# Masking attention scores with extra matmuls instead of memsets in a fused encoder step

### What does this kernel compute?

```python
k_chunk = jnp.arange(T) // CHUNK                # T = 256, CHUNK = 64

def one(args):                                  # Q_BLOCK = 128 queries
    q_blk, i = args
    q_chunk = (i * Q_BLOCK + jnp.arange(Q_BLOCK)) // CHUNK
    mask = k_chunk[None, :] <= q_chunk[:, None]
    return diff_attend(q_blk, k, v, lam, mask)

def diff_attend(q, k, v, lam, mask):
    s = jnp.einsum('bqhmd,bkhmd->bhmqk', q, k) * (A_DH ** -0.5)   # m: two maps
    if mask is not None:
        s = jnp.where(mask, s, -jnp.inf)
    p = jax.nn.softmax(s, axis=-1)
    a = p[:, :, 0] - lam * p[:, :, 1]
    return jnp.einsum('bhqk,bkhe->bqhe', a, v)
```

### Which lines change?

The two memsets that wrote -1e30 over the keys that lie ahead go. Each score matmul is cut in two: the keys up to the last 64 of the block, and the last 64. Onto the latter a one-row matmul is accumulated, of a constant row `mq` (-1e30 for the first 64 queries of the block, 0 for the others; the row is part of the constants before as well) with a row of ones. The generator yields once more for each of the two query blocks, so its last piece, which raises `scores_done`, comes after the tile's eighth group rather than after its sixth. The counts of VectorE's step semaphore follow.

```diff
--- before.py
+++ after.py
@@ -855,7 +855,7 @@
                 tb = dve.snap(l * TILES + j * MIX_N)
                 rb = dve.snap(l * RESULTS + j * MIX_N)
                 v = dve.snap(l * MIX_IT + j + 1)
-                st = Steps(dve, dve_mix, v * 23 - 23, 23)
+                st = Steps(dve, dve_mix, v * 19 - 19, 19)
 
                 def at(per, k):
                     return v * per + (k - per)
@@ -881,11 +881,6 @@
 
                 def negmax(h):
                     dve.wait_ge(scores_done, at(2, h + 1))
-                    for m in range(2):
-
-                        ahead = X[4 + m][0:CH, 0:512].rearrange("p (a b) -> p a b", b=P)[:, 1:3, CH:P]
-                        st.put(nc.vector.memset(ahead, -1e30))
-                    st.wait()
                     for m in range(2):
                         nc.vector.tensor_reduce(mx[:, m:m + 1], X[4 + m][:, 2 * P:3 * P], AX.X, ALU.max)
                         nc.vector.tensor_reduce(mx[:, 2 + m:3 + m], X[4 + m][:, 0:2 * P], AX.X, ALU.max)
@@ -1183,6 +1178,7 @@
 
 
                     q, k, kc = qr[:, h, :], kr[:, h, :], kcT[:, h, :]
+                    mq = cst[0:1, K_MQ:K_MQ + P]
                     yield
                     yield
                     if h == 0:
@@ -1197,7 +1193,13 @@
                     for at0, q0, nk in ((0, P, 2 * P), (2 * P, 0, P)):
                         for m in range(2):
                             r = slice(m * DH, (m + 1) * DH)
-                            mm(X[4 + m][:, at0:at0 + nk], q[r, q0:q0 + P], k[r, 0:nk], start=True, stop=True)
+                            mm(X[4 + m][:, at0:at0 + nk - CH], q[r, q0:q0 + P], k[r, 0:nk - CH], start=True, stop=True)
+                        yield
+                        for m in range(2):
+                            r = slice(m * DH, (m + 1) * DH)
+                            mm(X[4 + m][:, at0 + nk - CH:at0 + nk], q[r, q0:q0 + P], k[r, nk - CH:nk], start=True, stop=False)
+                        for m in range(2):
+                            mm(X[4 + m][:, at0 + nk - CH:at0 + nk], mq, cst[0:1, K_ONE:K_ONE + CH], start=False, stop=True)
                         yield
                     for at0, keys in ((0, kc), (PAST, k[:, TP:T])):
                         if at0:
```

### What did one profiled run look like?

One profiled execution on the slowest core, in us unless ns is written; L12 is line 12 of the kernel. 1 busy time (PEld: TensorE's weight loads), 2 busy tenths in 40 slices (PEclk: granted clock), 3 DMA queues, 4 the chain that ended last, 5 costly groups with the idle time before them and its releaser, 6 DMA issues.

```text
span 1576.8 us, 27006 instructions
## 1 busy us (share of the span) xinstructions
PE 1489.0 (94%) x9749; PEld 1386.9 (88%) x9749; DVE 875.6 (56%) x1436; ACT 621.1 (39%) x1028; POOL 257.0 (16%) x295
## 2 busy tenths in 40 slices
PE   4999999999999999999858999999999999999997
PEld 1889888898899999999847898988988999999996
DVE  3564736647456555555345647473665565555454
ACT  2443443344543433333233344343336344333342
POOL 3301203020004000022313030120300050000233
PEclk9998989989799999999978999898998999999998
DMA  4333333545144544544637634455541444444442
GB/s 140 87 110 98 109 113 120 120 84 115 60 160 134 160 137 155 161 130 159 108 52 108 128 90 111 94 106 119 118 126 56 159 131 154 144 160 162 147 146 68
DMA packets 195151, 190.78 MB, mean 121 GB/s; under 512 B 9078, under 2 KB 192188, under 8 KB 195100
## 3 DMA queue, kind: packets, MB, share of 16 engines
q1 hardware_dynamic: 191984, 181.76, 43.5%
q0 software_dynamic: 2688, 7.35, 1.2%
q10 hardware_dynamic: 428, 1.03, 0.2%
HBM read 181.45 MB, written 8.65 MB: 121 GB/s over the span
## 4 chain that ended last, share of the span: by engine, by line
PE 78%; DVE 5%; DMA 5%; issue 5%; POOL 5%; ACT 1%; SPq 1%; DVEq 0%; ACTq 0%; POOLq 0%
PE big L1125 22%; PE big L1126 20%; PE big L1127 20%; DMA w_raw<-in_w_in 5%; PE X L1256 2%; PE X L1291 2%; POOL E L503 2%; PE X L1255 2%; POOL rot L510 1%; PE X L1238 1%; POOL E L504 1%; PE X L1135 1%; PE X L1164 1%; DVE w_lo L798 1%; PE X L1396 1%
## 5 line engine op out<-in xcount | busy, mean ns | idle before, releaser
L1125 PE MATMUL big<-x_hi,w_hi 128*128 128x320 f32 x1984 | 651.0, 328 | 16.8 <-DVE z L869 9.8
L1126 PE MATMUL big<-x_lo,w_hi 128*128 128x320 f32 x1984 | 623.4, 314 | 0.0
L1127 PE MATMUL big<-x_hi,w_lo 128*128 128x320 f32 x1984 | 623.0, 314 | 0.0
L798 DVE TENSOR_TENSOR w_lo<-w_raw,w_hi 128x1024 fp32r<-128x1024 f32 (+1 forms) x330 | 415.7, 1262 | 142.6 <-ACT w_hi L535 142.3
L1125 PEld LDWEIGHTS big<-x_hi,w_hi 128*128 128x128 f32 x1984 | 381.4, 192 | 53.9 <-issue 25.1
L535 ACT CAST w_hi<-w_raw 128x1024 fp32r<-128x1024 f32 x328 | 331.2, 1039 | 165.5 <-PE big L1127 80.0
L1126 PEld LDWEIGHTS big<-x_lo,w_hi 128*128 128x128 f32 x1984 | 382.5, 193 | 3.0 <-issue 1.6
L1127 PEld LDWEIGHTS big<-x_hi,w_lo 128*128 128x128 f32 x1984 | 382.0, 193 | 0.0
L470 POOL TENSOR_TENSOR sqt<-xT 128x320 f32<-128x320 f32 x56 | 57.5, 1026 | 656.4 <-DVE xT L1078 422.7
L1125 PE MATMUL big<-h_hi,w_hi 128*128 128x320 f32 x352 | 108.6, 309 | 0.0
L1126 PE MATMUL big<-h_lo,w_hi 128*128 128x320 f32 x352 | 108.4, 308 | 0.0
(11 more groups left out here) (209 smaller groups left out, 1851.0 us busy)
## 6 DMA issues: line engine op xcount, KB each, us to landing
w_raw<-in_w_in SPq DMA_DIRECT2D x130, 512.0 KB, 8.0
w_raw<-in_w_f SPq DMA_DIRECT2D x120, 512.0 KB, 4.3
w_raw<-in_w_pb SPq DMA_DIRECT2D x16, 512.0 KB, 4.4
w_raw<-in_w_pa SPq DMA_DIRECT2D x16, 512.0 KB, 4.0
w_raw<-in_w_o SPq DMA_DIRECT2D x16, 512.0 KB, 4.3
w_raw<-in_w_ple_gate SPq DMA_DIRECT2D x16, 512.0 KB, 4.6
w_raw<-in_w_f SPq DMA_DIRECT2D x16, 384.0 KB, 3.6
k_raw<-in_cache_k SPq DMA_DIRECT2D x8, 256.0 KB, 8.6
```

Source lines behind the costliest of these rows:

```text
L798: tt(w_lo[:, t % 4, 0:nk, :], w_raw[:, (t // 2) % 2, 0:nk, (t % 2) * P:(t % 2 + 1) * P], w_hi[:, t % 4, 0:nk, :].bitcast(F32), ALU.subtrac ...
L1125: mm(out, wh, xh[:, k0 + k, :], start=start and k == 0, stop=False)
L1126: mm(out, wh, xl[:, k0 + k, :], start=False, stop=False)
L1127: last = mm(out, wl, xh[:, k0 + k, :], start=False, stop=stop and k == nk - 1)
```

### How long did it take before?

| what | value |
|---|---|
| time, median of 3 runs | 1581.44 us (1578.51 to 1582.31) |
| the profiled execution: its time, its span | 1578.51 us, 1576.8 us |
| TensorE matmuls (PE) | 1489.0 us busy, 94% of the span |
| TensorE weight loads (PEld) | 1386.9 us, 88% |
| VectorE (DVE) | 875.6 us, 56% |
| ScalarE (ACT) | 621.1 us, 39% |
| GpSimd (POOL) | 257.0 us, 16% |
| chain of waits that ended last | PE 78%; DVE, DMA, issue and POOL 5% each |
| mean granted TensorE clock | 0.954 of full speed |

### Faster or slower?

Run time went up by 2.8%.

The changed kernel takes 1626.94 us (median of four; 1622.63 to 1629.23) against 1579.97 us for the kernel before on the same chip, which is 47 us more. Three further runs, which the ratio counts too, took 1625.80, 1624.22 and 1615.17 us: the ratio is 1.0283, 95% interval 1.0246 to 1.0321. Predicted were 1605 us and at most 1622, so the time lies above the predicted range.

The account below looks back on a forecast made before the run. The prediction took TensorE to set the pace: 24 to 32 us of added matmuls and interruptions over 16 heads, less 5 us swallowed by waits, gave +19 to +27 us on 1581 us, so 1605 us, range 1593 to 1622.

Parts of the forecast that it names:

- TensorE sets the pace, and its added work is not hidden: TensorE, busy 94% of the span where the change acts: added matmuls lengthen the end, 1.5 to 2.0 us per head.
- A pair with 64 columns: Two 64-column matmuls on TensorE, scores or mask: 0.31 us on the line through wider pairs, 0.42 us as a bound.
- two more interruptions of the projection: Extra breaks per head in TensorE's projection matmuls, about 0.22 us each, 0.44 us together.
- Part is swallowed by the wait for the decay products: Behind an iteration's first head, after tile 7, TensorE waits 6.8 us in eight waits; 5 us were taken off.
- Reporting the scores later is harmless, and the memsets pay little: Scores reported two steps later leave their readers room; dropping VectorE's two memsets per head, 165 ns each, hardly pays.
- The step that failed: The sum over 16 heads: 24 to 32 us of added TensorE time, less 5 us swallowed, gives +19 to +27 us.
- switching to one-row matmuls may add some: A remark after the sum: on TensorE, changing to one-row matmuls may add time, with no size given.

### Why was the prediction wrong: the work was priced, the clock was not?

**The main cause of what was mis-sized.** About half of the 50 us between the profiled spans (1576.8 us before, 1626.9 after) is TensorE's clock. Short score matmuls together with one-row mask matmuls let the granted clock fall from 2.4 GHz to 1.2 behind the first head's scores, which stand in tile 7 of each iteration, and the stretch that followed, with the sample's scores and the recurrence's pair matmuls, ran at 1.2 GHz: tile 7 of the second iteration took 15.11 us at a mean clock of 0.77, against 10.52 us at 1.00 before. With nothing changed but the masks' rows, 128 instead of one (the added ones multiply zeros), the tile took 11.92 us at 1.00 and the kernel 1596.08 us instead of 1626.94.

Splitting each profiled span into work at full clock (span times mean clock) and time given to the half clock (the rest), an estimate that takes all work to be twice as long at half clock, in us:

| kernel | span | mean clock | at full clock | half clock took |
|---|---|---|---|---|
| before | 1576.8 | 0.954 | 1504.3 | 72.5 |
| scores split as in the change, mask left to VectorE's memsets | 1580.7 | 0.959 | 1515.9 | 64.8 |
| one-row mask matmuls on unsplit scores | 1586.0 | 0.958 | 1519.4 | 66.6 |
| the change (both) | 1626.9 | 0.940 | 1529.3 | 97.6 |
| the change without its two new yields | 1612.5 | 0.943 | 1520.6 | 91.9 |
| the change, masks of 128 rows | 1595.9 | 0.960 | 1532.1 | 63.8 |
| the same, one more 128-row matmul per query block | 1603.0 | 0.958 | 1535.7 | 67.3 |

The work roughly adds up: 11.6 us for the split and 15.1 us for the masks, 25.0 us for both. The clock doesn't: each part alone leaves it as good as before, both together cost 25 us. Span and clock of each single execution say the same of the half clock: 61 to 79 us before, 60 to 73 with the split alone but for one at 83, 49 to 72 with the masks alone, 81 to 104 with the change, 80 to 100 without its yields, and 64 to 69 and 67 to 77 in the two kernels with 128-row masks. The Trainium skill, "TensorE: Matmul & The Clock Gate", section Terms, puts the penalty of throttled time at that time multiplied by one minus the clock's ratio. The trace agrees roughly: 15.11 us at a mean of 0.77 hold 6.9 us at half clock, of which 3.5 us are lost, and tile 7 is 3.2 us longer than with 128-row masks, whose own masks are slightly cheaper.

**TensorE sets the pace, and its added work is not hidden: right.** The prediction gave 1.5 to 2.0 us per head. Tile 11 of the second iteration, which holds the second head's scores and where the clock held, grew from 7.42 to 9.36 us: 1.94 us. Inside that sum two terms were off and cancelled. A pair with 64 columns was put at 0.31 to 0.42 us; a mask pair cost 0.58. And two more interruptions of the projection were counted where one came, since the last piece now stands at the tile's end, right ahead of matmuls that interrupt it anyway.

**Part is swallowed by the wait for the decay products: right, but less.** The prediction took 5 us off TensorE's wait behind tile 7; that wait fell from 6.8 us to 3.1, so 3.7 us went. Two of its eight occurrences held 5.6 us of it: the 2.51 us of the first iteration went, the 3.06 us of the first iteration of layer 2 stayed (3.07 after), and the other six held 0.21 us each.

**Reporting the scores later is harmless, and the memsets pay little: right.** VectorE idled 71.8 us for the scores instead of 30.8, and TensorE was not late behind it: in the second iteration, tiles 12 to 14 took 5.84, 5.32 and 3.62 us before and after.

**The step that failed** is the last: from these terms the prediction summed +19 to +27 us. The full-clock part of the span did grow by 25.0 us. But all prices had been read from rows at full clock, and the sum took it that the clock would stay where it was; the prediction's remark that switching to one-row matmuls may add some had no number and did not speak of the clock. In place of that the half clock took about 25 us more (97.6 against 72.5). The profile before had warnings: its mean clock was 0.954, and at the end of the second iteration, in tile 15 with its short 64-row matmuls, a stretch of 18.81 us ran at 0.73 with TensorE busy all through. A change that put more short matmuls beside the recurrence's pair matmuls needed a term for another stretch of that kind, about 3 us in each of 8 iterations.

**What the runs settle, and what they don't.** That the scores run up to the tile's end is not enough: with the split and the new yields but the mask left to memsets the kernel took 1583.34 us (1578.09 before). That masks have one row is not enough either: on unsplit scores they took 1583.89 us, with a fall in tile 7 in only two of eight iterations. Both together cost 2.8%. Full rows take two thirds of it back (1596.08 us), and with one more 128-row matmul per query block, in a stretch longer than that of the change, 1608.27 us were still 19 less than the change; in both the clock held in tile 7 in all eight iterations. Not settled is why one-row masks do this: the runs don't separate the single row from the longer time that a one-row pair takes (0.58 us against 0.46). Nor is it settled where in the iteration a fall lands: without the two new yields the kernel took 1615.81 us, with tile 7 at full clock in the second iteration and tile 11 at 0.83 in the third. The falls at an iteration's end also vary: with 128-row masks its last tile took 14.34 us at 1.00 in one iteration and 20.25 at 0.66 in the next, and with the masks alone it took 14.34 us once, which made good for the falls in tile 7. So a few us between kernels are no proof of anything.

### What carries over to other kernels?

Moving a small operation onto the engine that sets the pace costs what the operation takes there, and idle time on the engine it leaves is worth nothing. When a change adds short or thin matmuls between dense ones, look up the granted clock by stretch before and after, and give the sum a term for it: busy time alone shows nothing, since TensorE was at 100% in the very stretch at half clock. If a thin matmul must stay, fill it up to all rows with zeros; here that took the kernel from 1626.94 to 1596.08 us. The memsets on VectorE were still faster, at 1578.09 us beside it.

### What did the runs show of the hardware that was not expected?

- The clock fell while TensorE was almost always busy: 7.66 of the 8.20 us ahead of the fall, and 7.00 of 7.00 us behind it. In the kernel before, 7.66 busy us in a stretch of 8.20 at the same place were followed by no fall.
- A mask matmul of 128 rows was no dearer than one of a single row, and a pair was cheaper. Its weight load had a median of 190 ns against 186, and a pair took 0.46 us (175.89 to 176.35 in the second iteration) against 0.58 at the same clock. The Trainium skill, "TensorE: Matmul & The Clock Gate", section "LDWEIGHTS (loading the stationary operand)", says that a weight load's time goes by its columns and not by its rows; the two medians agree.
- Two changes that each cost less than 0.5% alone (+0.3% for splitting the scores, +0.4% for the one-row masks) cost 2.8% together.
